# A hybrid decoder on eight cores: buffers, weight slots, head order and gate placement in the prefix

### What is the reference?

```python
def gla_layer(h, s0, g_norm, w_in, w_gate_up, b_gate, g_onorm, w_out):
    xn = rmsnorm(h, g_norm)
    proj = xn @ w_in
    q, k, v, r, glow = jnp.split(proj, [1024, 2048, 4096, 6144], axis=-1)
    logg = jax.nn.log_sigmoid(glow @ w_gate_up + b_gate) / 16
    # 4 heads, 256 key and 512 value columns each
    o, S = gla_chunked(q, k, v, logg, s0)   # S <- exp(sum g) S + sum_s (k_s exp(b_last - b_s))^T v_s
    o = rmsnorm(o, g_onorm) * silu(r)
    return h + o @ w_out, S

def trunk(x, ...):                          # D_MODEL 2048, 4 prompts of 2048 tokens, 32 samples of 8
    h, S = gla_layer(x, ...)
    k, v = split(rmsnorm(h, g_norm_kv) @ w_kv)
    h = swa_layer(h, k, v, ...)             # sliding window of 128 with sinks
    return rmsnorm(h, g_final), S, k, v
```

### What was edited?

In the prefix, each of the seven x tiles gets a buffer of its own, so their loads no longer wait for earlier tiles; the first two main tiles wait for tiles 0 and 1 instead of 6 and 4. The key weights of two heads share one 2 MB slot as halves, and the other slot takes value weights. The heads go in the order 1, 2, 3, 0, so that the value weights of head 0, loaded last, also serve the main part, and one load of value weights goes away. The wide gates of head 0 are issued after the first two of the four pieces of K instead of ahead of K. On ScalarE the squaring of main tile 0 goes ahead of PEL(0), on VectorE its scaling ahead of pkd(0).

```diff
-        xf = [A.alloc([128, D], F32) for _ in range(2)] + [A.at(MT0, [128, D], F32)]
+        xf = [A.alloc([128, D], F32) for _ in range(2)] + [A.at(MT0, [128, D], F32)] + [A.at(R1 + 8192 * i, [128, D], F32) for i in range(4)]
...
-        XF = {("p", t): f"xf{t % 3}" for t in range(7)} | {("m", n): f"xf{n % 2}" for n in range(10)}
+        XF = {("p", t): f"xf{t}" for t in range(7)} | {("m", n): f"xf{n % 2}" for n in range(10)}
+        HP = (1, 2, 3, 0)
         WL = []
-        for kind, h in (("k", 0), ("k", 1), ("vp", 0), ("k", 2), ("vp", 1), ("k", 3), ("vp", 2), ("vp", 3)):
...
-            def PLG(h):
-                for dc in range(2):
+            def PLG(h, dcs=(0, 1)):
+                for dc in dcs:
...
             def PKT(h):
-                wt = wtile("k", h)
-                e.wait_ge(*at(f"w{WN['k', h] % 2}", "k", h))
+                e.wait_ge(*at(f"wk{h % 2}", "k", h))
                 for c, (c0, n) in enumerate(PCHUNKS):
                     for dc in range(2):
+                        wc = 256 * (h % 2) + dc * 128
...
                         freed[b] = ("pkd", h, c, dc)
+                        if h == 0 and c == 0:
+                            PLG(0, (dc,))
...
             def PS(h):
-                wt = wtile("vp", h)
-                e.wait_ge(*at(f"w{WN['vp', h] % 2}", "vp", h))
+                wt = wbuf[0 if h == 3 else 1]
+                e.wait_ge(*(at("w0", "v", 0) if h == 3 else at("w1", "vp", h)))
...
             e.wait_ge(*at("wgu",))
-            PLG(0)
             PKT(0)
             PLG(1)
...
             e.wait_ge(*at("nbn",))
             PE_(0)
+            SQM(0)
             PEL(0)
-            SQM(0)
             PE_(1)
...
             pscan(0, 1)
+            scale_m(0)
             pkd(0)
-            scale_m(0)
...
-                if n >= 2:
-                    e.wait_ge(*at(*WL[n - 2][2]))
+                e.wait_ge(*at(*(WL[n - 2][2] if n >= 2 else ("ps", 2, 1) if n else ("pkt", 3, 1, 1))))
...
+            def kload(h):
+                src = w_in_a[:, 1024 + 256 * HP[h]:1280 + 256 * HP[h]].rearrange("(k p) n -> p k n", p=128)
+                off = 256 * (h % 2)
+                for kh in range(2):
+                    e.dma_start(out=wbuf[0][:, kh * 8:(kh + 1) * 8, off:off + 256], in_=src[:, kh * 8:(kh + 1) * 8, :]).then_inc(
+                        *dma(f"wk{h % 2}", *(("k", h) if kh else ("first", h))))
+
+            def vload(h):
+                src = w_in_a[:, 2048 + 512 * HP[h]:2560 + 512 * HP[h]].rearrange("(k p) n -> p k n", p=128)
+                for kh in range(2):
+                    e.dma_start(out=wbuf[1][:, kh * 8:(kh + 1) * 8, :], in_=src[:, kh * 8:(kh + 1) * 8, :]).then_inc(
+                        *dma("w1", *(("vp", h) if kh else ("first", h))))
+
             e.dma_start(out=wgu[:], in_=wgu_d).then_inc(*dma("wgu"))
-            e.wait_ge(*at(XF["p", 3], "p", 3))
-            wload(("k", 0))
+            e.wait_ge(*at(XF["p", 2], "p", 2))
+            kload(0)
             e.wait_ge(*at(XF["p", 6], "p", 6))
-            wload(("k", 1))
-            wload(("vp", 0))
-            wload(("k", 2))
-            wload(("vp", 1))
-            wload(("k", 3))
-            wload(("vp", 2))
-            wload(("vp", 3))
+            kload(1)
+            vload(0)
+            e.wait_ge(*at("pkt", 0, 1, 1))
+            kload(2)
+            e.wait_ge(*at("pkt", 1, 1, 1))
+            kload(3)
+            for h in range(1, 3):
+                e.wait_ge(*at("ps", h - 1, 1))
+                vload(h)
...
             for t, rows, T in PLOADS:
-                if t >= 3:
-                    e.wait_ge(*at("xb" + side(t - 3), "p", t - 3))
-                e.dma_start(out=xf[t % 3][:], in_=rows).then_inc(*dma(XF["p", t], "p", t))
+                e.dma_start(out=xf[t][:], in_=rows).then_inc(*dma(XF["p", t], "p", t))
             for n, rows, T in MLOADS:
-                ph, u = ("m", n - 2) if n >= 2 else ("p", (6, 4)[n])
+                ph, u = ("m", n - 2) if n >= 2 else ("p", n)
```

More of the change, by code:

```diff
@@ L380, in PLG @@
                                 e.wait_ge(*at("glow", "p", t))
-                        e.matmul(psum[b][:, 0:n], lhsT=wgu[:, h * 256 + dc * 128:h * 256 + (dc + 1) * 128], rhs=glowTp[0:16, c0:c0 + n],
+                        e.matmul(psum[b][:, 0:n], lhsT=wgu[:, HP[h] * 256 + dc * 128:HP[h] * 256 + (dc + 1) * 128], rhs=glowTp[0:16, c0:c0 + n],
                                  start=True, stop=True).then_inc(*done("plg", h, dc, c))
@@ L385, in PKT @@
             def PKT(h):
-                wt = wtile("k", h)
-                e.wait_ge(*at(f"w{WN['k', h] % 2}", "k", h))
+                e.wait_ge(*at(f"wk{h % 2}", "k", h))
                 for c, (c0, n) in enumerate(PCHUNKS):
                     for dc in range(2):
+                        wc = 256 * (h % 2) + dc * 128
                         b = take((0, 1, 4, 5)[2 * c + dc], "pkt", h, c, dc)
                         for k in range(15):
-                            e.matmul(psum[b][:, 0:n], lhsT=wt[:, k, dc * 128:(dc + 1) * 128], rhs=xTp[:, k, c0:c0 + n], start=k == 0, stop=False)
-                        e.matmul(psum[b][:, 0:n], lhsT=wt[:, 15, dc * 128:(dc + 1) * 128], rhs=xTp[:, 15, c0:c0 + n], start=False, stop=True).then_inc(*done("pkt", h, c, dc))
+                            e.matmul(psum[b][:, 0:n], lhsT=wbuf[0][:, k, wc:wc + 128], rhs=xTp[:, k, c0:c0 + n], start=k == 0, stop=False)
+                        e.matmul(psum[b][:, 0:n], lhsT=wbuf[0][:, 15, wc:wc + 128], rhs=xTp[:, 15, c0:c0 + n], start=False, stop=True).then_inc(*done("pkt", h, c, dc))
                         freed[b] = ("pkd", h, c, dc)
+                        if h == 0 and c == 0:
+                            PLG(0, (dc,))
             def PKN(h):
@@ L765, in PE_ @@
                             e.wait_ge(*at("pcum", h - 1, dc))
-                        act(gqp[:, dc, c0:c0 + n], psum[6 + c][:, 0:n], AF.Exp, scale=-1.0, bias=nbn[:, 2 * h + dc:2 * h + dc + 1]).then_inc(*done("pnle", h, dc, c))
+                        act(gqp[:, dc, c0:c0 + n], psum[6 + c][:, 0:n], AF.Exp, scale=-1.0, bias=nbn[:, 2 * HP[h] + dc:2 * HP[h] + dc + 1]).then_inc(*done("pnle", h, dc, c))
                     e.wait_ge(*at("pnle", h, dc, 1))
@@ L784, in PS @@
                     e.wait_ge(*at("ps", h, dc))
-                    act(Sf[:, h, dc, :], psum[4 + dc][:, :], AF.Copy).then_inc(*done("Sp", h, dc))
+                    act(Sf[:, HP[h], dc, :], psum[4 + dc][:, :], AF.Copy).then_inc(*done("Sp", h, dc))
             def values(h):
@@ L890, in scalar @@
             for t in range(7):
-                SQ("p", t, 128, xf[t % 3], xbp[t], ss0, rs0)
+                SQ("p", t, 128, xf[t], xbp[t], ss0, rs0)
                 if t >= 2:
@@ L1183, in vector @@
             for t in range(7):
-                scale("p", t, 128, xf[t % 3], xbp[t], rs0)
+                scale("p", t, 128, xf[t], xbp[t], rs0)
                 if t:
```

### What did one profiled run look like?

One profiled execution on the slowest core, in us unless ns is written; L12 is line 12 of the kernel. 1 busy time (PEld: TensorE's weight loads), 2 busy tenths in 40 slices (PEclk: granted clock), 3 DMA queues, 4 the chain that ended last, 5 costly groups with the idle time before them and its releaser, 6 DMA issues.

```text
span 1404.1 us, 21976 instructions; the slowest of 8 cores (1397.5 to 1404.1 us)
## 1 busy us (share of the span) xinstructions
PE 1288.6 (92%) x7738; PEld 681.2 (49%) x7738; DVE 560.6 (40%) x930; ACT 554.0 (39%) x1119; POOL 100.0 (7%) x132
## 2 busy tenths in 40 slices
PE   3779999999999999999989698899999999988994
PEld 2446665553454455345434243355655555533441
DVE  3444543035414522551355243332245454553135
ACT  5353522235506522550542232332146465663221
POOL 0010000000000000000001111100000000000001
PEclk9789999999999999999999899999999999999998
DMA  8686778642744554384438865746444444463756
GB/s 217 133 136 141 130 113 140 81 69 78 130 61 69 141 63 67 83 151 61 61 92 182 168 137 150 154 78 119 61 62 84 62 73 73 61 113 86 138 135 233
DMA packets 117009, 153.88 MB, mean 110 GB/s; under 512 B 5544, under 2 KB 91112, under 8 KB 114680
## 3 DMA queue, kind: packets, MB, share of 16 engines
q0 software_dynamic: 90256, 90.74, 42.4%
q1 hardware_dynamic: 25208, 61.09, 14.8%
q10 hardware_dynamic: 1440, 0.65, 0.2%
HBM read 197.78 MB, written 29.10 MB: 162 GB/s over the span
## 4 chain that ended last, share of the span: by engine, by line
PE 81%; DMA 6%; issue 5%; ACT 4%; DVE 3%; SPq 0%; ACTq 0%; DVEq 0%; POOL 0%; POOLq 0%
PE ps L341 27%; PE ps L641 15%; PE ps L494 9%; PE ps L600 5%; ACT arena L728 4%; PE ps L415 4%; PE ps L392 4%; DMA arena<-xw 2%; DMA h1s<-arena 2%; PE ps L676 2%; PE ps L346 2%; PE ps L427 2%; PE ps L342 2%; DVE arena L1040 1%; PE ps L606 1%
## 5 line engine op out<-in xcount | busy, mean ns | idle before, releaser
L341 PE MATMUL ps<-sb_wbuf,arena 128*128 128x512 bf16 (+1 forms) x1890 | 430.6, 380 | 4.9 <-DVE arena L1040 4.9
L1040 DVE TENSOR_TENSOR arena<-ps,arena 128x512 f32<-128x512 f32 (+7 forms) x320 | 189.5, 600 | 566.6 <-PE ps L495 161.3
L728 ACT ACTIVATE arena<-arena 128x512 bf16<-128x512 f32 (+9 forms) x363 | 264.7, 751 | 355.8 <-DVE arena L1040 278.2
L728 ACT ACTIVATE arena<-ps 128x512 bf16<-128x512 f32 (+9 forms) x319 | 172.0, 581 | 372.0 <-PE ps L342 135.7
L341 PEld LDWEIGHTS ps<-sb_wbuf,arena 128*128 128x128 bf16 (+1 forms) x1890 | 179.9, 98 | 228.5 <-issue 23.4
L641 PE MATMUL ps<-arena,sb_wbuf 128*128 128x384 bf16 (+1 forms) x1440 | 230.0, 313 | 0.0
L641 PEld LDWEIGHTS ps<-arena,sb_wbuf 128*128 128x128 bf16 x1440 | 138.4, 98 | 83.0 <-issue 12.0
L494 PE MATMUL ps<-arena,sb_wbuf 128*128 128x384 bf16 (+1 forms) x720 | 128.1, 330 | 0.0
L1040 DVE TENSOR_TENSOR arena<-ps,sb_gvec 128x512 bf16<-128x512 bf16 (+4 forms) x142 | 105.2, 777 | 55.6 <-PE ps L347 35.1
L600 PE MATMUL ps<-sb_wbuf,arena 128*128 128x512 bf16 (+1 forms) x480 | 116.7, 395 | 0.0
L346 PE MATMUL ps<-sb_ident,arena 128*128 128x128 bf16 (+1 forms) x520 | 49.3, 229 | 64.7 <-ACT arena L728 36.5
(11 more groups left out here) (110 smaller groups left out, 839.8 us busy)
## 6 DMA issues: line engine op xcount, KB each, us to landing
sb_wbuf<-w_in_a POOLq DMA_DIRECT2D x24, 1024.0 KB, 16.9
arena<-xw SPq DMA_DIRECT2D x16, 1024.0 KB, 8.3
sb_wbuf<-w_in_b POOLq DMA_DIRECT2D x16, 1024.0 KB, 14.1
sb_wbuf<-w_in_a POOLq DMA_DIRECT2D x24, 512.0 KB, 18.0
arena<-xw SPq DMA_DIRECT2D x36, 256.0 KB, 5.4
arena<-st_in SPq DMA_DIRECT2D x16, 512.0 KB, 9.2
ssamp<-arena SPq DMA_DIRECT2D x16, 512.0 KB, 2.8
sb_wbuf<-w_out_a POOLq DMA_DIRECT2D x8, 1024.0 KB, 18.7
```

The costliest lines, as they stand in the source:

```text
L341: e.matmul(psum[b][:T, 0:nco], lhsT=xTt[:, k, c0:c0 + T], rhs=wt[:, k, wc:wc + nco], start=k == 0, stop=False)
L728: return e.activation(out=out, in_=in_, func=func, **kw)
L1040: return e.tensor_tensor(out=out, in0=in0, in1=in1, op=op)
```

### How long did it take before?

| what | value |
|---|---|
| time, median of 3 runs | 1405.7 us (1402.91 to 1408.77) |
| profiled execution: its own time | 1405.66 us |
| profiled execution: span of the slowest core (8 cores) | 1404.1 us (1397.5 to 1404.1) |
| TensorE busy | 1288.6 us, 92% of the span |
| VectorE, ScalarE, GpSimd busy | 560.6, 554.0, 100.0 us |
| TensorE, first / second slice of 35 us | 3 and 7 tenths, later ones 8 to 9 |
| transfers of the hardware queue q1 | 61.09 MB, 14.8% of 16 engines' span |
| chain that ended last | PE 81%, DMA 6%, issue 5%, ACT 4%, DVE 3% |

### What was predicted before the run?

The prediction took the prefix's chain, from constants through tiles and head 0's keys to ScalarE's gates, as the bound. K 7.2 us earlier, not all arriving, less 3 for constants, left 3 to 6, centre 4.2: 1401.5 us, range 1396 to 1406.

### What happened to the run time?

About level: a run takes 0.35% less time than it did.

| | before | changed |
|---|---|---|
| time, median of 21 runs | 1408.32 us | 1402.81 us |
| ratio to before, 95% interval | 1 | 0.9965 (0.9951 to 0.9978) |
| profiled execution: its own time | 1405.66 us | 1405.93 us |
| profiled execution: spans of the 8 cores, mean | 1400.7 us | 1395.6 us |

The ratio is 4.9 us (3.1 to 6.9) of 1408. The changed kernel is 0.35% faster, within the half per cent, and inside the range. The medians are of all runs, while the ratios leave out the slower runs, in which some cores ran at a lower granted clock.

A forecast was written before the change was run, and what follows sets the result against it.

The forecast's parts named there:

- The hole ahead of K: TensorE in the prefix, last gate projection to first key product: 5.4 us fall away with the gates between K's pieces.
- What of that arrives: Prefix, ScalarE's chain from the gates of head 1: some 5.8 us earlier; TensorE's 6.46 us of idling behind it stay.
- The late constants: Start of the prefix: all seven tiles queue at once, the last constant may share with a fourth tile, an estimated 3 us.
- its way to the other side: Prefix: constants come behind all seven tiles, some 13.6 us late against 7.2 gained, about 1412 us; chance of slower 0.05.
- The tile buffers: ScalarE in the prefix: its 1.84 us wait for tile 6 goes, as that tile has its own buffer.
- The weights, the step that failed: Key order, merged slots and the saved 4 MB load: they release no TensorE wait, so nothing is added.
- the chain's 5.8 us: Prefix: the ScalarE chain that the gates of head 1 open, and that releases TensorE, put some 5.8 us earlier.
- K's 7.2 us: TensorE in the prefix: K would start near 49.2 us, 7.2 us earlier, though not all of that arrives.

### Why the forecast of a small gain came out right, and which terms were off

The forecast was a gain of 3 to 6 us, 4.2 at the centre, and the measured ratio is 0.9965 (0.9951 to 0.9978), 4.9 us. The main cause is the new place of head 0's wide gates, which now stand between the pieces of K, the product with that head's key weights, and not ahead of it. With that edit alone the kernel took 0.9967 of the time before (0.9942 to 0.9993), and with the whole change but the gates put back ahead of K it took 1.0002 (0.9978 to 1.0027). Unless a profiled core is named, the numbers within the kernel below are means over the eight cores of one profiled execution. Soon behind the gates of heads 0 and 1 TensorE comes to the transposes of main tile 0; their release, and the start of the values (the first product of the main part), show how much of an earlier K arrives.

- **The hole ahead of K.** The forecast had 5.4 us of gates between the last gate projection and the first key product fall away. They did: on the profiled core K started 0.2 us after the projection's last matmul had ended. With the gates alone moved, K started at 50.3 us instead of 56.5.
- **What of that arrives.** The forecast said that ScalarE's chain through the gates of heads 0 and 1 releases the next transposes, 5.8 us earlier, and that the wait ahead of them stays. It stayed, 5.58 us instead of 6.46 on the profiled cores. With tiles 3 to 6 held until the constants had landed, so that the constants cost nothing, the release came 7.0 us earlier than before (73.1 against 80.1). One term of that chain was mis-sized: 6.0 us had been carried over from before for K's first group of matmuls, and with the gates moved it took 3.4 us, at a granted clock of 1.00 instead of 0.52 on the profiled cores. That is 2.6 us, more than the 1.2 us by which the estimate fell short; the forecast doesn't list the other terms of the 5.8, so where the rest went can't be said.
- **The late constants.** The forecast took off an estimated 3 us, because the last of the four constants might share the DMA engines with a fourth tile; its way to the other side had them behind all seven tiles, 13.6 us late. The first transposes, which wait for them, started 3.7 us later (21.9 against 18.2). Holding back tiles 3 to 6 brought them to 17.9 us, released main tile 0 3.6 us sooner than the change did, and the kernel took 0.9930 (0.9905 to 0.9956) against 0.9965 (0.9951 to 0.9978), intervals that just overlap. So the term was right in kind, and 0.7 us short. (The 3.4 us a tile that it rests on is for a million bytes; a tile of 1024 KB comes to 3.6 by the same figures.) On this the page "DMA: Bandwidth & Descriptors" of the Trainium skill says, under "Queues, rings and completion order", that each DMA engine takes turns between the queues that hold work for it, packet by packet; the trace is in line with such sharing, in that on the profiled cores a 4 KB constant on another queue landed after 13.0 us beside three queued tiles, 17.4 beside seven and 14.2 with four of the seven held back, but no row shows the turns themselves.
- **The tile buffers.** The forecast counted 1.84 us for the wait for tile 6. It is worth about that much, but only with the constants on time: K started at 49.1 us with tiles 3 to 6 behind the constants, and at 50.9 with each load gated by the tile three before. As the change has it, the early loads give back more than they gain: the kernel before with these loads alone took 1.0000 of its time (0.9985 to 1.0014), with the values 1.3 us later.
- **The weights, the step that failed.** The forecast said that the merged slots, the head order and the saved load release no TensorE wait, and added nothing. In the prefix that holds: with these alone the values started at 229.5 us, not earlier than the 228.6 before. Yet that kernel took 0.9976 (0.9958 to 0.9994), about 3.4 us less. The only stretch that was shorter was the output projection some 500 us later, which has three long waits for loads and stores: 252.3 us against 255.4. How lighter weight loads in the prefix could shorten it stays open, and beside the early tile loads their gain was not seen (1.0002 with the gates put back, against 1.0000 with the tile loads alone).

The sum thus came out closer than its terms, and part of that was luck. By its own terms the chain's 5.8 us less 3 us for the constants leaves 2.8 us; the centre of 4.2 equals K's 7.2 us less 3 instead, as if all of it arrived. In the profiled executions the values started 3.4 us earlier with the whole change, between these two, and the output stage was 1.8 us shorter, which had not been counted; together 5.2 us, beside the 4.9 of the timed runs. The forecast time of 1401.5 us also started from 1405.7, the median of three runs; with all 21 the kernel before stands at 1408.3.

### What carries over to other kernels?

A load that is issued earlier can be paid for by whatever shares the DMA engines with it: before giving every tile its own buffer, see which small transfer the first instruction waits for, and let that one land first (here a single wait ahead of the fourth tile started the main part at 220.8 us instead of 225.3). Where short dependent steps stand ahead of a long product that doesn't need them, put them between the product's pieces; besides the hole, this can give back the clock that the idling cost. And a part of a change that lies on no critical wait of its own stage should still be timed alone: the weight loads here lay on none, and with them alone the kernel took 0.9976 of its time, by a way that is not known.

### What did the runs show of the hardware?

The granted clock decided how long K's first piece took: the same first 15 key matmuls took 5.3 us on average in the kernel before, where TensorE had idled 0.93 and 2.67 us between the gates ahead of them (profiled core), and 3.4 us in the changed one, where it was busy right up to them. The granted clock in the piece was 0.52, close to the lower level, and 1.00, the upper one. Over the eight kernels the piece's length went by the place of the gates alone: 5.2 to 5.4 us on average with the gates ahead of K, 3.4 us without; on one core 1.01 us of idling just ahead of K left it at 3.40 us. The page "TensorE: Matmul & The Clock Gate" of the Trainium skill says, in Part 1, that the array runs at 1.2 GHz unless it has been busy, and at 2.4 GHz then; these rows agree.

The second surprise is how unequal the cores are where stores wait beside weight loads: between the prefix and the output projection every core took the same time to 0.1 us (377.7 us from the second head's load of query and key weights to the second block of output weights), and in the output stage cores of one execution took 247.0 to 263.8 us.
